# First block's feed-forward: the low parts of the weight chunks move from GpSimd to VectorE

## The diff under test

GpSimd's loop over the chunks of a layer ends ahead of the first feed-forward chunk. VectorE makes the low parts of all 66 feed-forward chunks of a layer in order: the first two around the additions of the attention's output, three ahead of each of the first two gate scalings, and then, for each hidden block, one ahead of the gate's scaling, one between the scaling and the gated product, and one behind it. They count on the same semaphore as before, so loads and TensorE wait for the same counts.

```diff
--- before.py
+++ after.py
@@ -76,6 +76,7 @@
 N2_NARROW = N2_QUERY + 4
 HEADS_FIRST = 3
 DVE_LOW1 = (0, 1, 2, 3)
+FF_AHEAD = 2
 HEADS_ON_DVE = (2, 3)
 DVE_LOW = (0, *range(6, N2_QUERY), *(N2_QUERY + 2 * h + k for h in HEADS_ON_DVE for k in range(2)))
 HOME2 = [c % PAIR2 for c in range(N2_QUERY - 4)] + [4, 5, 0, 1, 2, 3] + [PAIR2 + c % QUERY_PAIRS for c in range(N2_QUERY + 2, N2)]
@@ -1377,19 +1378,11 @@
 
             def split_layer(n, raws, pairs, pause, between):
 
-                turn = max(raws, pairs)
-                head = max(turn, pause)
-                head += (n - head) % turn
-                for c in range(head):
+                for c in range(n - 3 * FF_BLOCKS):
                     if c == pause:
                         between()
                     if c not in DVE_LOW1:
                         low_part(c, c, raws, pairs, n)
-                if pause == head:
-                    between()
-                with pool.Fori(0, (n - head) // turn) as i:
-                    for k in range(turn):
-                        low_part(i * turn + (head + k), head + k, raws, pairs, n)
 
             def gains_of_gate():
 
@@ -2216,9 +2209,20 @@
                     x = x_res[:, t, halves[c]]
                     V.tensor_tensor(x, x, acc[2 * t + c], ALU.add).then_inc(x_added, 1)
 
+                def first_ff_low_part(c):
+
+                    dve.wait_ge(hi_ready, c + 1)
+                    dve.wait_ge(w_used, c - PAIR1 + 1)
+                    V.tensor_tensor(w_lo[c % PAIR1], raws_at[c % RAW1], w_hi[c % PAIR1].bitcast(F32),
+                                    ALU.subtract).then_inc(lo_ready, 1)
+
+                base = N1 - 3 * FF_BLOCKS
+                dve.wait_ge(lo_ready, low_parts1(base - 1))
+                first_ff_low_part(base)
                 for t in range(TT):
                     added(t, 0)
                 empty_transposed(B, "fT", col1_sb[:, DT:2 * DT], (0, 1))
+                first_ff_low_part(base + 1)
                 for t in range(TT):
                     added(t, 1)
                 dve.wait_ge(x_added, 2 * TT)
@@ -2236,9 +2240,19 @@
                     dve.wait_ge(hid_full, i * 2 + (u + 1))
                     V.tensor_tensor(hid[:, u, :], ps[:, FF_BANK + u, 0:SEQ], r_rows, ALU.mult).then_inc(gate_scaled, 1)
 
-                base = N1 - 3 * FF_BLOCKS
                 up = lambda u: ps[:, FF_BANK + u, SEQ:2 * SEQ]
+
+                def ff_low_part(i, k):
+
+                    c = base + k
+                    dve.wait_ge(hi_ready, i * 6 + (c + 1))
+                    dve.wait_ge(w_used, i * 6 + (c - PAIR1 + 1))
+                    V.tensor_tensor(w_lo[c % PAIR1], raws_at[c % RAW1], w_hi[c % PAIR1].bitcast(F32),
+                                    ALU.subtract).then_inc(lo_ready, 1)
+
                 for u in range(2):
+                    for k in range(3):
+                        ff_low_part(0, FF_AHEAD + 3 * u + k)
                     scaled(0, u)
                     gated(0, 2, u, base, 2, hid[:, u, :], up(u), False)
                     if l == 0 and u == 0:
@@ -2249,10 +2263,22 @@
                         parts_of_turns()
                     elif l == DEPTH - 1:
                         bounded_turns()
-                with dve.Fori(1, FF_BLOCKS // 2) as i:
+
+                def ff_step(i, u, n):
+                    if n > 0:
+                        ff_low_part(i, FF_AHEAD + 3 * u)
+                    scaled(i, u)
+                    if n > 1:
+                        ff_low_part(i, FF_AHEAD + 3 * u + 1)
+                    gated(i, 2, u, base, 2, hid[:, u, :], up(u), True)
+                    if n > 2:
+                        ff_low_part(i, FF_AHEAD + 3 * u + 2)
+
+                with dve.Fori(1, FF_BLOCKS // 2 - 1) as i:
                     for u in range(2):
-                        scaled(i, u)
-                        gated(i, 2, u, base, 2, hid[:, u, :], up(u), True)
+                        ff_step(i, u, 3)
+                ff_step(FF_BLOCKS // 2 - 1, 0, 3)
+                ff_step(FF_BLOCKS // 2 - 1, 1, 1)
                 for t in range(TT):
                     for c in range(2):
                         dve.wait_ge(out_full, LAST_SUMS1 - 2 * TT + 2 * t + c + 1)
```

## The computation

```python
for l in range(DEPTH):                     # DEPTH = 2
    ...                                    # mixing: x = x + concat(ret, da) @ w_out[l]
    h = rms_norm(x, ffn_norm_g[l])
    x = x + (jax.nn.silu(h @ w_gate[l]) * (h @ w_up[l])) @ w_down[l]
```

## Where the time went without the edit

| | before |
|---|---|
| time, median of 3 runs | 2217.64 us (2213.98 to 2218.23) |
| the profiled execution's own time | 2214.69 us |
| its span in the trace | 2212.4 us |
| busy: TensorE (PE) | 1922.1 us, 87% of the span |
| busy: VectorE (DVE) | 1443.8 us, 65% |
| busy: GpSimd (POOL) | 1182.2 us, 53% |
| busy: ScalarE (ACT) | 944.7 us, 43% |
| GpSimd's low parts in the first block (line 1375, with the second block's 224 in all) | 547.0 us, 2450 ns each |
| mean granted TensorE clock | 0.986 |

### Its profile

How to read it: one execution, slowest core, us unless ns; L and a number is a source line. 1 busy time by engine, 2 the same in 40 slices (tenths; PEclk the granted TensorE clock), 3 DMA queues, 4 the chain that set the end, 5 groups by cost and what they waited for, 6 DMA issues and landing times.

```text
span 2212.4 us, 26836 instructions
## 1 busy us (share of the span) xinstructions
PE 1922.1 (87%) x8560; PEld 1264.9 (57%) x8560; DVE 1443.8 (65%) x3211; ACT 944.7 (43%) x2292; POOL 1182.2 (53%) x799
## 2 busy tenths in 40 slices
PE   8999999999999989888778777799888887777876
PEld 7889998889989755443223222397554442232322
DVE  7543328543337887776777766578887777767665
ACT  6644446644445643433334333357434333233332
POOL 5758876758884145676344444141466654444441
PEclk9999999999999999999999999999999999999999
DMA  6536665536657499999999999774999999999997
GB/s 193 158 112 191 190 180 168 162 106 191 190 170 254 154 389 420 421 422 421 422 421 422 421 422 421 317 256 160 390 420 421 422 421 422 421 422 421 422 421 304
DMA packets 119147, 700.17 MB, mean 316 GB/s; under 512 B 14465, under 2 KB 14465, under 8 KB 52993
## 3 DMA queue, kind: packets, MB, share of 16 engines
q0 software_dynamic: 73728, 536.90, 58.5%
q1 hardware_dynamic: 44752, 161.95, 23.4%
q10 hardware_dynamic: 560, 0.01, 0.0%
HBM read 697.77 MB, written 1.05 MB: 316 GB/s over the span
## 4 chain that ended last, share of the span: by engine, by line
PE 41%; DMA 38%; DVE 10%; POOL 4%; ACT 4%; issue 3%; SPq 0%; POOLq 0%; DVEq 0%; ACTq 0%
PE ps L718 40%; DMA arena<-in_table,arena 20%; DMA late_row<-in_table,arena 14%; DMA row_sb<-in_table,arena 3%; DVE arena L2298 2%; DVE arena L2671 1%; DVE w_split L2276 1%; POOL w_split L1375 1%; POOL arena L1463 1%; DVE late_row L2671 1%; POOL late_row L1463 1%; DMA raw<-in_stream 1%; ACT diag L1852 1%; ACT w_split L1504 0%; ACT arena L1846 0%
## 5 line engine op out<-in xcount | busy, mean ns | idle before, releaser
L1375 POOL TENSOR_TENSOR w_split<-raw,w_split 128x1024 fp32r<-128x1024 f32 x224 | 547.0, 2450 | 294.7 <-ACT w_split L1504 162.4
L718 PE MATMUL ps<-late_row,diag 128*128 128x512 f32 x984 | 464.6, 612 | 119.5 <-ACT diag L1852 119.5
L718 PE MATMUL ps<-hT_both,w_split 128*128 128x256 f32 (+2 forms) x3968 | 507.6, 288 | 19.1 <-DVE hT_both L2365 17.6
L718 PEld LDWEIGHTS ps<-hT_both,w_split 128*128 128x128 f32 (+1 forms) x3968 | 491.0, 192 | 39.1 <-issue 28.9
L718 PE MATMUL ps<-arena,diag 128*128 128x512 f32 x904 | 422.3, 607 | 94.9 <-ACT diag L1852 94.8
L1463 POOL DMA_INDIRECT late_row<-in_table,arena x246 | 274.0, 1114 | 316.7 <-PE ps L718 273.5
L2671 DVE CUSTOM_DVE_ANT_0 late_row<-late_row,x_res 128x1024 f32<-128x1024 f32 x246 | 308.7, 1259 | 155.8 <-DMA late_row<-in_table,arena 152.5
L1463 POOL DMA_INDIRECT arena<-in_table,arena x226 | 259.3, 1147 | 273.0 <-PE ps L718 222.5
L718 PEld LDWEIGHTS ps<-late_row,diag 128*128 128x128 f32 x984 | 182.2, 193 | 385.0 <-ACT diag L1852 196.7
L2671 DVE CUSTOM_DVE_ANT_0 arena<-arena,x_res 128x1024 f32<-128x1024 f32 x226 | 286.9, 1279 | 147.4 <-DMA arena<-in_table,arena 145.5
L1504 ACT ACTIVATE w_split<-raw 128x1024 fp32r<-128x1024 f32 x260 | 272.5, 1058 | 242.7 <-DMA raw<-in_stream 225.6
(11 more groups left out here) (304 smaller groups left out, 1743.9 us busy)
## 6 DMA issues: line engine op xcount, KB each, us to landing
raw<-in_stream SPq DMA_DIRECT2D x266, 512.0 KB, 4.3
distances<-in_stream SPq DMA_DIRECT2D x14, 512.0 KB, 4.6
row_sb<-in_row SPq DMA_DIRECT2D x2, 2048.0 KB, 12.6
late_row<-in_table,arena POOLq DMA_INDIRECT x246, 30.1
arena<-in_table,arena POOLq DMA_INDIRECT x226, 26.6
arena<-in_sub SPq DMA_DIRECT2D x2, 1024.0 KB, 7.7
arena<-in_stream SPq DMA_DIRECT2D x4, 512.0 KB, 5.3
late_row<-in_stream SPq DMA_DIRECT2D x4, 512.0 KB, 4.2
```

Of the source, the lines that this page charges most:

```text
L718: ins = nc.tensor.matmul(o, lhsT, rhs, start=start, stop=stop)
L1375: pool.tensor_tensor(w_lo[pair], raws_at[RAW_HOME[at] if narrow == N2_NARROW else at % raws], w_hi[pair].bitcast(F32), ALU.subtract).then_ ...
```

## Forecast, written ahead of the run

The prediction took TensorE to bound the feed-forward. It added 2.3 us a layer in the openings, 4.6 in two, then about 1 for drift, to a base of 2217.64 us, forecasting 2223 us, range 2214 to 2243.

## Measured

New time over old: 1.0031, so close to no change.

| | before | after |
|---|---|---|
| time, median of 20 runs | 2213.39 us (2210.59 to 2218.23) | 2220.45 us (19 of them 2218.21 to 2224.79) |
| the profiled execution's own time | 2214.69 us | 2221.35 us |
| its span in the trace | 2212.4 us | 2219.3 us |
| busy: VectorE | 1443.8 us | 1533.0 us |
| busy: GpSimd | 1182.2 us | 864.7 us |

The changed kernel is slower: the ratio is 1.0031, 95% interval 1.0025 to 1.0037. One of its 20 runs took 4994.83 us, for a reason that nothing recorded shows, and is left out of the ratio. With more runs of the kernel before, its median is 2213.39 us rather than the 2217.64 us of the first three.

What follows compares the result with a forecast made beforehand.

Steps and rivals of the forecast that it cites:

- The loop gains nothing, as TensorE bounds it: Feed-forward loop: TensorE is busy 55.00 of 55.00 us at full clock, so a faster low part alone buys nothing.
- VectorE has room for three more low parts a block: Feed-forward loop: three low parts of 1.22 us and a shorter hidden low half make some 6 us, below TensorE's 8.5.
- A drift of the in-order loop: Feed-forward loop: a buffer's turn takes about 8.6 us against 8.5; 4 us of slack absorb it; sum allows about 1.
- The low part ahead of the second additions: Opening: puts 1.2 us more on the path to the transposes; a faster sum of squares may return about 0.5.
- The second block's gate waits 1.6 us for its low part: Opening: that block's first low part comes only behind VectorE's copy of the scales, 0.42 + 1.22 = 1.6 us later.
- The strongest way to the other side: Opening and tail: GpSimd's silence shortens serial VectorE steps by more than low parts add, for 2212 us; faster 0.10.

## Afterwards

### Why the prediction was right, and the term that its sum lacked

The changed kernel takes 2220.45 us where the kernel before takes 2213.39 us, a ratio of 1.0031 (95% interval 1.0025 to 1.0037). The main cause is one low part that VectorE makes too late, in the opening of each of the two feed-forwards (from the first hidden block's gate to the first down product). The low part of the second hidden block's gate chunk stands behind VectorE's copy of the scales, which TensorE has just spread over the rows. TensorE, which used to go on to that gate at once, waits 1.78 us for it in each layer; in the trace its clock then falls to half for some 3.4 us. Moving that one instruction ahead of the copy shows it: the ratio to the kernel before became 1.0000 (0.9991 to 1.0009), with all 66 low parts of each layer still on VectorE.

- **The loop gains nothing, as TensorE bounds it: right.** TensorE stays busy for 55.00 of 55.00 us at full clock (166 to 221 us of the span). The last matmul of the first layer's loop is 3.97 us later than before, the loop's first down product 4.00 us. What GpSimd gave back was 547.0 - 228.9 = 318.1 us of its busy time (lines 1375 before and 1376 after), none of it on the path in the loop. With the loop alone on VectorE (61 of a layer's 66 low parts) the ratio was 1.0004 (0.9995 to 1.0013).
- **VectorE has room for three more low parts a block: right.** They take 1.22 us each. The hidden low half (the subtraction that gives the low part of the gated product) fell from 1622 to 424 ns at the median and from 1461 to 428 ns in the mean as GpSimd went silent. VectorE is busy 31.70 of 55.00 us, which is 4.9 us of a block's 8.5, less than the forecast 6. The Trainium skill, "SBUF — State Buffer", section "SBUF: two separate sides", says that VectorE and GpSimd share a pair of ports as an exclusive lock, which an operation of VectorE with two SBUF inputs needs against one of GpSimd that reads SBUF, and that the loser is blocked. By that rule this operation, with two inputs in SBUF, should be hit. The traces agree, and the operations beside it that read one input from PSUM took about 420 ns before and after. How often it is hit depends on when it starts: with the opening alone moved GpSimd kept the loop, and the operation took 425 ns at the median and 737 in the mean; at 248.15 us, for instance, it ran between two low parts of GpSimd.
- **A drift of the in-order loop (low part, load, high part, silu, product, low part), estimated at 8.6 us a turn: not seen.** The prediction's text counts nothing for it, and its sum 1 us. A block takes 8.50 us after as before, and the gated product starts 1.48 us behind the gate's scaling at 187.95 us and still at 323.95 us, so nothing adds up. VectorE's scaling of the gate still waits for TensorE in each block:

```profile
247.45 0.42 DVE L2241 TENSOR_TENSOR arena<-ps,arena 128x256 f32<-128x256 f32 x1 [3.55 <-PE ps L719]
...
255.95 0.42 DVE L2241 TENSOR_TENSOR arena<-ps,arena 128x256 f32<-128x256 f32 x1 [3.55 <-PE ps L719]
```

- **The low part ahead of the second additions (of the attention's output) costs 1.2 us less 0.5: near in size, 0.53 us, but by parts that partly cancel.** The scales come 7.92 us behind the start of the first block's gate with the change, and 7.39 us in the kernel before. The first sum of squares behind the additions had taken 2.23 us and takes 1.22 us now, twice the forecast gain; behind it VectorE now waits 0.36 us for ScalarE's part of the transposed rows, where it had gone on at once. In the kernel before:

```profile
145.17 2.23 DVE L2056 CUSTOM_DVE_ANT_0 arena<-x_res 128x1024 f32<-128x1024 f32 x1
...
147.33 1.65 DVE L2012 SCALAR_TENSOR_TENSOR hT_both<-ps,col_sb,hT_both 128x256 fp32r<-128x256 f32 x4
```

and in the changed kernel:

```profile
144.10 1.23 DVE L2216 TENSOR_TENSOR w_split<-raw,w_split 128x1024 fp32r<-128x1024 f32 x1
145.24 1.28 DVE L2210 TENSOR_TENSOR x_res<-x_res,ps 128x512 f32<-128x512 f32 x2
146.56 1.22 DVE L2049 CUSTOM_DVE_ANT_0 arena<-x_res 128x1024 f32<-128x1024 f32 x1
...
148.15 1.66 DVE L2005 SCALAR_TENSOR_TENSOR hT_both<-ps,col_sb,hT_both 128x256 fp32r<-128x256 f32 x4 [0.36 <-ACT hT_both L1520]
```

With the late low part moved ahead of the copy the whole opening is 0.34 us longer than before.

- **The second block's gate waits 1.6 us for its low part: right.** From the scales to that gate it is 0.76 us before and 2.44 us after, 1.68 us more. This term and the one above are together 2.21 us a layer, where the prediction had 2.3.
- **The term that was missing: TensorE's clock.** The sum left the matmuls behind the wait at the duration that they had in the kernel before, at full clock. They took 7.34 us to the first down product in place of 5.85: 1.49 us a layer, 3.0 us in two, more than two fifths of the loss. With the wait filled by 13 matmuls whose result nothing uses, the clock stayed at full speed and the opening was 1.49 us shorter in both layers (2218.61 us in all). The traces so put the fall down to TensorE's idleness: it follows three of the four idle waits and neither of the two filled ones. Loads do not bring it: in the second layer it came before any load ran behind the wait. The Trainium skill, "TensorE: Matmul & The Clock Gate", section "What's actually happening", says that a gate passes the full clock or half of it by how busy the engine has been recently. The traces agree: only 1.00 and 0.50 occur as steady levels, and the fall follows the idle waits. Yet with the opening alone on VectorE a wait of 1.78 us was followed by the half clock in the first layer, and one of 1.77 us by the full clock in the second.
- **The strongest way to the other side, a faster opening and tail through GpSimd's silence (2212 us): it did not come.** The silence gave about 1 us in the sum of squares, on a path that had grown by a low part of 1.22 us and the wait above. It also took away one small wait, 0.26 us of TensorE for a late low part of GpSimd in the second layer; that stretch, from the first down product to the next gate, is 0.42 us shorter. In the kernel before:

```profile
486.27 6.01 PE L718 MATMUL ps<-hT_both,w_split 128*128 128x256 f32 x48 [0.26 <-POOL w_split L1375]
```

The sum as the traces have it: (0.53 + 1.68 + 1.49) x 2 = 7.4 us, less about 0.55 in the second layer's loop, is 6.9 us, as the spans differ. The prediction had 4.6 us for the openings and 1 us for drift, 5.6 us where 7.06 were measured. It set them on a base of 2217.64 us that more runs put at 2213.39 us. That the forecast 2223 us lies above the measured 2220.45 us, and not below it, is owed to this base, 4.25 us too high; on 2213.39 us the same terms give 2219.0 us.

What stays open: how often the clock falls behind this wait, and what decides it. It did in three of the four openings that have an idle wait of 1.77 or 1.78 us in a trace. The lower ratio of the opening alone (1.0021, against 1.0031) fits one fall fewer, 1.5 us of 2213 being 0.0007, but only the profiled execution has a trace that shows it. The 3.0 us of the clock are the traces' figure: the times do not show them clear of noise, as 2218.45 us with the opening alone, with idle waits, is no more than 2218.61 us with the waits filled.

### What to carry to other kernels

Where a helper's work moves to an engine that keeps its own steps in order, the loop is the easy part: look at the first turn, where the moved work has no lead yet, and put each piece into a stretch in which the new engine waits anyway (here 1.64 us of idle VectorE ahead of the copy, for a piece of 1.22 us). When a change makes TensorE wait between dense matmuls, as here for 1.78 us, price the matmuls behind the wait at the half clock as the bad case: here 1.68 us of waiting cost 3.17 us in a traced opening. Read the granted clock in windows of half a microsecond, also behind the wait, as the mean over the stretch (0.93) hides it.

### What the runs showed of the hardware that was not expected

- Behind an idle wait of 1.78 us between dense matmuls the clock fell to 1.2 GHz in three traced openings, 0.2, 0.6 and 1.3 us after the work had resumed and for some 3.4 us each time; the idle time itself was at a granted clock of 1.00. With 13 matmuls (1.90 us) in that wait and 0.23 us of it left idle, the clock stayed at 2.4 GHz in both layers.
- The fall is not certain: behind one wait of 1.77 us the clock stayed at 1.00.
- VectorE's subtraction of 128x256 elements with both inputs in SBUF took 1622 ns at the median beside GpSimd's subtractions and 424 ns with GpSimd silent; with one input in PSUM it took about 420 ns in both.
